# A decoder layer's prologue: w_in blocks kept in SBUF, one table product, norm and K groups inside the attention ticks, casts without gates

**Trace summary.** One profiled execution on the slowest core, in us unless ns is written; L12 is line 12 of the kernel. 1 busy time (PEld: TensorE's weight loads), 2 busy tenths in 40 slices (PEclk: granted clock), 3 DMA queues, 4 the chain that ended last, 5 costly groups with the idle time before them and its releaser, 6 DMA issues.

```text
span 3635.7 us, 70563 instructions; the slowest of 8 cores (3626.8 to 3635.7 us)
## 1 busy us (share of the span) xinstructions
PE 3403.8 (94%) x21814; PEld 1689.2 (46%) x21814; DVE 1694.0 (47%) x3882; ACT 2035.5 (56%) x4020; POOL 155.7 (4%) x290
## 2 busy tenths in 40 slices
PE   4766989999999999999999999999999999999898
PEld 2333444444445445444445545444444445444344
DVE  1333634636454553735555463734545363643432
ACT  2455665666456565666546466566646466664321
POOL 1000000010000000010000000010000000010000
PEclk7877899999999999999999999999999999999999
DMA  9999765535554555545464644645464554544554
GB/s 233 222 166 169 136 154 177 151 119 165 167 178 150 176 144 157 165 131 166 139 208 129 193 137 141 177 131 165 145 197 140 165 158 140 171 124 145 164 170 138
DMA packets 484818, 582.31 MB, mean 160 GB/s; under 512 B 16527, under 2 KB 449103, under 8 KB 484468
## 3 DMA queue, kind: packets, MB, share of 16 engines
q1 hardware_dynamic: 434132, 517.05, 46.2%
q0 software_dynamic: 37856, 48.16, 8.7%
q10 hardware_dynamic: 12480, 12.58, 1.3%
HBM read 553.54 MB, written 61.87 MB: 169 GB/s over the span
## 4 chain that ended last, share of the span: by engine, by line
PE 82%; DMA 6%; ACT 4%; issue 3%; DVE 3%; ACTq 0%; POOL 0%; DVEq 0%; SPq 0%; POOLq 0%
PE ps L1084 24%; PE ps L1038 21%; PE ps L1024 9%; PE ps L1047 8%; PE ps L1194 6%; PE ps L1070 5%; PE ps L1206 4%; DMA s_arena<-w_ada 2%; PE ps L1012 2%; ACT s_on L1401 1%; ACT s_Pt L1422 1%; DMA s_hT<-s_Kt 1%; DMA s_wslot<-wb 1%; DMA s_wslot<-wb_in 1%; DMA s_x<-w_ada 1%
## 5 line engine op out<-in xcount | busy, mean ns | idle before, releaser
L1422 ACT ACTIVATE s_Pt<-ps,s_nbias 128x512 bf16<-128x512 f32 (+3 forms) x1280 | 730.1, 622 | 553.6 <-PE ps L1194 473.3
L1038 PE MATMUL ps<-s_hT,s_wslot 128*128 128x512 bf16 x4096 | 978.7, 381 | 32.4 <-DMA s_wslot<-wb 15.2
L1084 PE MATMUL ps<-s_wslot,s_arena 128*128 128x512 bf16 x4096 | 935.2, 379 | 0.0
L1084 PEld LDWEIGHTS ps<-s_wslot,s_arena 128*128 128x128 bf16 x4096 | 379.9, 98 | 409.6
L1038 PEld LDWEIGHTS ps<-s_hT,s_wslot 128*128 128x128 bf16 x4096 | 371.0, 98 | 426.4 <-issue 59.9
L1704 DVE TENSOR_TENSOR s_arena<-s_arena 128x512 bf16<-128x512 bf16 x512 | 217.5, 425 | 581.4 <-ACT s_arena L1432 573.4
L1432 ACT ACTIVATE s_arena<-ps 128x512 bf16<-128x512 f32 x448 | 266.9, 597 | 315.1 <-PE ps L1038 312.6
L1047 PE MATMUL ps<-s_wslot,s_hT 128*128 128x512 bf16 x1536 | 355.0, 383 | 21.1 <-DMA s_wslot<-wb_in 18.8
L1024 PE MATMUL ps<-s_hT,s_wslot 128*128 128x512 bf16 x1536 | 346.5, 384 | 0.0
L1206 PEld LDWEIGHTS ps<-s_Vn,s_Pt 128*128 128x128 bf16 x4352 | 220.2, 99 | 139.6 <-issue 39.7
L1683 DVE TENSOR_TENSOR s_Pt<-s_Pt,s_Mown 128x256 bf16<-128x256 bf16 (+1 forms) x512 | 129.9, 258 | 330.0 <-ACT s_Pt L1422 316.2
(11 more groups left out here) (188 smaller groups left out, 3194.7 us busy)
## 6 DMA issues: line engine op xcount, KB each, us to landing
s_wslot<-wb SPq DMA_DIRECT2D x256, 1024.0 KB, 5.9
s_wslot<-wb_in SPq DMA_DIRECT2D x93, 1024.0 KB, 6.6
s_R<-x SPq DMA_DIRECT2D x124, 512.0 KB, 7.6
s_wslot<-wb_out SPq DMA_DIRECT2D x32, 1024.0 KB, 7.4
out<-s_x SPq DMA_DIRECT2D x60, 512.0 KB, 4.0
wb<-w_ff POOLq DMA_DIRECT2D x16, 1024.0 KB, 33.9
s_hT<-s_Kt POOLq DMA_DIRECT2D x224, 64.0 KB, 3.5
s_arena<-w_ada SPq DMA_DIRECT2D x4, 2048.0 KB, 25.3
```

The lines of the kernel that those rows point to most:

```text
L1038: mm = e.matmul(ps[k][:, :], lhsT=wv(sl)[:, kc, c0:c0 + 128], rhs=hT[1][:, kc, :], start=(kc == 0), stop=(kc == 7), skip_group_check=True)
L1084: mm = e.matmul(ps[k][:, :], lhsT=uT[:, fc, tt * 128:(tt + 1) * 128], rhs=wv(sl)[:, fl, :], start=(fc == 0), stop=(fc == 31), skip_group_c ...
L1422: e.activation(out=Pt[:, (2 * st + par) % NPT, lo:TB], in_=ps[k][:, lo:TB], func=AF.Exp, bias=nbias[:, h:h + 1], scale=1.0).then_inc(free[ ...
```

**Old kernel.**

| | before |
|---|---|
| time, median of 3 runs | 3648.82 us (3647.68 to 3653.11) |
| profiled execution | 3637.3 us, span of its slowest core 3635.7 us |
| TensorE busy | 3403.8 us (94%) |
| TensorE busy, 0 to 100 us | 48.4 us |
| TensorE busy, 100 to 300 us | 139.0 us |
| TensorE busy, 300 to 400 us | 75.8 us |
| TensorE busy, 400 to 560 us | 143.3 us |
| mean share of the 16 DMA engines, first two slices of 91 us | 90% or more |
| HBM read, written | 553.54 MB, 61.87 MB |

**Computes.**

```python
D_MODEL, BATCH, SEQ, D_FF = 1024, 32, 2048, 4096
c_act = jax.nn.silu(c)
ada = c_act @ w_ada[l] + b_ada[l]                 # 1024 x 6144
shift_a, scale_a, gate_a, shift_m, scale_m, gate_m = jnp.split(ada, 6, axis=-1)
h = modulate(rmsnorm(x, g_mix[l]), shift_a, scale_a)
proj = h @ w_in[l]                                # gq, gk, gv, gr, gg, mq, mk, mv
log_a = jax.nn.log_sigmoid(gg @ w_gla_gate[l] + b_gla_gate[l]) / GLA_TAU
o_gla = gla_mixer(gq, gk, gv, log_a)              # chunked scan
o_gla = rmsnorm(o_gla, g_gla_out) * jax.nn.silu(gr)
o_moba = moba_mixer(mq, mk, mv, rel_bias)         # own block and top 3 of the earlier blocks of 256
y = jnp.concatenate([o_gla, o_moba], axis=-1) @ w_out[l]
x = x + gate_a * y
h = modulate(rmsnorm(x, g_mlp[l]), shift_m, scale_m)
x = x + gate_m * (jnp.square(jax.nn.relu(h @ w_ff1[l])) @ w_ff2[l])
return rmsnorm(x, g_final)
```

**Modification.**

- Six column blocks of w_in are cast from f32 straight into SBUF and stay there for blocks 0 and 1 (three of them for block 2 too); they are stored to `wb_in` from SBUF later. Before, three were cast into slots, three went from HBM to HBM, and all were loaded again for each later block.
- The bias tables of 8 heads come from one pair of products and one small store; a transposing read and four products with a reversed identity make the table in SBUF. Before, each head had its pair of products and a store of 384 KB.
- w_ada slices 0 to 3 each have a buffer; slices 4 to 11 go one after another through one buffer of two halves. Before, there were two buffers in turn.
- Norm, transposes and K groups of blocks 1 and 2 are items in the ticks of blocks 0 and 1, and their x rows are loaded ahead.
- The casts of w_ff1 and w_ff2 are issued in a row after chunk 3 of block 0. Before, 14 of 16 waited for a point of the work each.

```diff
@@ class Plan
-        self.direct = {}
-        self.items += [("aw", 0), ("aw", 1)]
+        self.direct = {sl: ("in", c0) for sl, c0 in enumerate((2064, 1552, 2576, 1024, 512, 0))}
+        self.items.append(("aw", 0))
         for tt in range(NT):
             self.load("xl", 0, tt)
-        self.tab(0)
-        self.tab(1)
...
+        self.items += [("aw", 1), ("aw", 2), ("aw", 3)]
+        for half in range(2):
+            self.bank(("tab", half), 6 + half)
+        self.items.append(("tab",))
...
@@ def front
+            if 0 < n <= LAG:
+                s = 1, 0
+                add(("km", n, T))
+                add(("sqk", n, T))
...
             if n == 0:
-                self.qslot = self.wslot(("in", 1552, 512))
-                self.vslot = self.wslot(("in", 2576, 512))
...
+                for tt in range(NT):
+                    self.load("xl", 1, tt)
+                add(("aw", 4))
...
-            s = self.vslot if n == 0 else self.slot(n, ("in", 2576, 512))
+            s = (2, 0) if n <= LAG else self.slot(n, ("in", 2576, 512))
...
+            if n < LAG:
+                sr, sv = (3, 0), (4, 0)
...
-            s = self.wslot(("in", 0, 512)) if n else sq
+            s = self.wslot(("in", 0, 512)) if n >= LAG else (5, 0)
@@ def ticks (AM_AT = ({6: 4, 24: 5, 44: 6}, {10: 10, 34: 11, 40: 12}))
-            if n < 2 and t == 52:
-                j = 7 + 4 * n
-                self.am(j, 4)
-                self.ada(j - 1, 5)
-            if n == 1 and t == 58:
-                self.ada(11, 5)
+            if n < 2 and t in AM_AT[n]:
+                j = AM_AT[n][t]
+                if j < 12:
+                    self.am(j, 4)
+                if j > 4:
+                    self.ada(j - 1, 5)
...
+            if not prev:
+                if t in (4, 6, 8, 10):
+                    add(("st", n + 1, 0, (t - 4) // 2))
+                if t == 10:
+                    add(("rs", n + 1, 0))
+                if t in (11, 13, 15, 17):
+                    add(("xs", n + 1, 0, (t - 11) // 2))
+                if t == 20:
+                    for tt in range(NT):
+                        self.load("xr" if n else "xl", 0 if n else 2, tt)
+                if t in (26, 29, 32, 35):
+                    self.tp2(n + 1, (t - 26) // 3)
+                if t in (46, 49, 52, 55):
+                    self.take(("K", n + 1, (t - 46) // 3), "F")
+                    add(("K", n + 1, (t - 46) // 3, (0, 0)))
@@ SyncE, table store
-                    e.dma_start(out=A(toep, h * TOEPN, [[LT, 128], [1, LT]]), in_=Gtabs[h % 4]).then_inc(tw[h], 16)
+                    e.dma_start(out=A(toep, 0, [[LT, 8], [1, LT]]), in_=tab8).then_inc(tw, 16)
@@ GpSimd
             cast_to_slot(0)
             e.dma_start(out=wgg[:], in_=w_gd_d.ap().rearrange("(k p) n -> p k n", p=128)).then_inc(wgg_in, 16)
-            slices_in(1)
+            e.wait_ge(ada_in[2], 16)
             cast_to_slot(1)
-            store_slot(0)
+            e.wait_ge(ada_in[3], 32)
             cast_to_slot(2)
...
+            ready(e, ("am", 0))
+            cast_to_slot(3)
+            ready(e, ("am", 3))
+            cast_to_slot(4)
+            e.wait_ge(tw, 16)
+            e.dma_start(out=Mrev, in_=A(toep, 128, [[1, 128], [LT, 8], [1, 256]])).then_inc(tr, 16)
+            cast_to_slot(5)
+            ready(e, ("bo", 0))
+            for sl in range(6):
+                store_slot(sl)
             for i in range(2):
+                ready(e, ("bo", 1 + i))
+                cast_out_cols(i)
+            for i in range(8):
                 if i == 0:
-                    ready(e, ("qk", 0, 3))
...
+                    ready(e, ("bo", 3))
+                cast_ff1(i)
             for i in range(8):
-                if i < 4:
-                    ready(e, ("bo", i))
-                elif i < 7:
-                    ready(e, (("K", "V", "qk")[i - 4], 1, 3))
...
-            for i in range(8):
-                r0, c0 = 1024 * (i % 4), 512 * (i // 4)
-                if i < 4:
-                    ready(e, ("bo", 4 + i))
-                elif i < 6:
-                    ready(e, (("K", "V")[i - 4], 2, 3))
...
+                cast_ff2(i)
```

More of the change, by code:

```diff
@@ L25 @@
 LT = 768
-TOEPN = 128 * LT + 1024
 NPT = 4
@@ L72, in host_consts @@
         cf[32 * (h // 2) + h % 2, 320 + h] = 1.0
-    cb = np.zeros((128, 288), np.float32)
+    cb = np.zeros((128, 416), np.float32)
     cb[:, 0:128] = np.eye(128)
     cb[:, 128:256] = np.where(j <= i, 1.0, 0.0)
+    cb[:, 288:416] = np.eye(128)[::-1]
     cb[0:64, 256] = 1.0
@@ L105, in __init__ @@
         self.at = {}
-        self.wuse = [0] * NW
+        self.wuse = [1] * NW
         self.wnext = 0
@@ L121, in __init__ @@
         self.nfix = 0
-        self.direct = {}
-        self.items += [("aw", 0), ("aw", 1)]
+        self.direct = {sl: ("in", c0) for sl, c0 in enumerate((2064, 1552, 2576, 1024, 512, 0))}
+        self.items.append(("aw", 0))
         for tt in range(NT):
             self.load("xl", 0, tt)
-        self.tab(0)
-        self.tab(1)
[L128 to L146, removed]
+        self.items += [("aw", 1), ("aw", 2), ("aw", 3)]
[3 more added lines that the diff above has]
+        for tt in range(NT):
+            self.items.append(("st", 0, 0, tt))
+        self.items.append(("rs", 0, 0))
+        for tt in range(NT):
+            self.items.append(("xs", 0, 0, tt))
+        for j in range(4):
+            self.bank(("am", j), 4 + j % 2)
+            self.items.append(("am", j))
+            self.bank(("at", j), 6 + j % 2)
+            self.items.append(("at", j))
         for half in range(2):
@@ L192, in group @@
             self.wlast[slot] = key
[L194 to L197, removed]
     def am(self, j, bank=None):
@@ L220, in tp, with tp2 @@
         self.items.append(("tp", g, w, half))
+    def tp2(self, g, kp):
+        for kc in (2 * kp, 2 * kp + 1):
+            self.take(("tp", g, 0, kc), "F")
+        self.items.append(("tp2", g, kp))
     def front(self, n):
@@ L231, in front @@
                 add(("seq", b))
-            s = self.slot(n, ("in", 2064, 512))
-            if n == 0:
-                self.qslot = self.wslot(("in", 1552, 512))
-                self.vslot = self.wslot(("in", 2576, 512))
[L236 to L251, removed]
-                for tt in range(NT):
[L253 to L257, removed]
@@ L258, in front @@
-            if n == 0:
-                sv = self.wslot(("in", 512, 512))
-                add(("aw", 5))
+            self.group("gg", n, 0, None)
+            if 0 < n <= LAG:
+                s = 1, 0
+                add(("km", n, T))
+                add(("sqk", n, T))
+                if prev:
+                    self.early(n, ("out", 0))
+                for i in range(4):
+                    self.group("Q", n, i, s)
+                    if i == 1:
+                        self.gz(n)
+                        add(("gz2", n))
+            else:
+                s = (0, 0) if n == 0 else self.slot(n, ("in", 2064, 512))
+                for i in range(4):
+                    self.group("K", n, i, s)
+                    if f > 0:
+                        add(("fin", f - 1, i))
+                    if i == 1:
+                        self.gz(n)
+                add(("km", n, T))
+                add(("gz2", n))
+                add(("sqk", n, T))
+                s = (1, 0) if n == 0 else self.slot(n, ("in", 1552, 512))
+                if prev and (n, ("out", 0)) not in self.ahead:
+                    self.early(n, ("out", 0))
+                if f > 0:
+                    for tt in range(NT):
+                        add(("so", f - 1, tt))
+                for i in range(4):
+                    self.group("Q", n, i, s)
@@ L265, in front @@
             if n == 1:
-                self.am(8)
-                self.ada(7)
+                self.am(7)
+                self.ada(6)
         if prev and f % self.nblk == 0:
@@ L284, in front @@
         if here:
-            s = self.vslot if n == 0 else self.slot(n, ("in", 2576, 512))
+            s = (2, 0) if n <= LAG else self.slot(n, ("in", 2576, 512))
+            if n == LAG:
+                self.wnext = 3
+                sr = self.wslot(("in", 1024, 512))
+                sv = self.wslot(("in", 512, 512))
             for i in range(4):
@@ L300, in front @@
                         add(("xs", f, 1, tt))
[L301 to L303 removed]
             if n == 1:
[L305 to L306 removed]
+                self.am(8)
+                self.ada(7)
         elif prev:
@@ L341, in front @@
             if n == 0:
-                self.am(6)
-                self.ada(5)
+                for i in range(4):
+                    self.take(("mo", i), "A")
+                    add(("mo", i))
     def kn(self, n):
@@ L448, in ticks @@
                 self.tp(f + 1, 1, (t - 33) // 2, [0, 1, 2, 3])
-            if n + 1 < self.nb:
+            if not prev:
[6 more added lines that the diff above has]
+                if t == 20:
```

(160 more changed lines are left out.)

94 lines of the change are left out of this document (29 added, 65 removed).

**Outcome.** The edit hardly moved the run time (+0.42%).

The changed kernel takes 3663.53 us against 3648.82 us (medians of 7 runs each). The ratio of the changed kernel to the one before is 1.0042, with a 95% interval from 1.0027 to 1.0057: slower by about 15 us, where 75 us less were forecast.

The account below looks back on a forecast made before the run. The prediction took the DMA engines, not TensorE, to set the pace in the kernel's head. Savings of 102 us, less 24 and 3 us given back, made about 75 us off: 3574 us, range 3535 to 3620.

Parts of the forecast that it names:

- 15 us from w_ada slices asked for at once: Start of the kernel: 15 of the 38.6 us waited for w_ada slices before anything can be projected would go.
- 30 us from the table stores and the slice behind them: Prologue: smaller bias table stores, and the w_ada slice that waited 26.9 us behind them, would save 30 us.
- 25 us from x rows and norm moved into the attention: Prologue: x loads, norm and K groups moved into attention stages, where TensorE waits anyway, would save 25 us.
- 32 us from the w_in reload: Prologue: the whole wait for a reload of a w_in block, 31.8 us on the chain, would go.
- FF1 blocks wanted earlier than their casts end, 3 us given back: First FF1 block: wanted some 80 us earlier, its casts ending little earlier; 1 to 5 us lost, 3 in the sum.
- 24 us given back for w_ada slices 4 to 11 passing through one buffer: Single w_ada buffer: slices 8 and 9 wanted within about 15 us of the one before; two waits of about 12 us.
- The forecast's way to a slower kernel: Sixteen casts in one queue delay w_ada slices and third-block K rows; eight slices at 25 us more, near 3670 us; slower 0.05.
- the 99 us off that its other terms give: Prologue: the 102 us of savings on the chain less 3 us for the first FF1 block, without the single-buffer loss.

**Why the prediction was wrong.**

The direction was forecast with a chance of 0.91, and it was wrong: 15 us slower, not 75 us faster. The terms, with what the traces show:

- *15 us from w_ada slices asked for at once:* borne out. Block 0 starts at 66.7 us in place of 81.9.
- *30 us from the table stores and the slice behind them, 25 us from x rows and norm moved into the attention:* the mechanisms were right, the net was not. From the start of block 0 to its last projection took 51 us in place of 84, but block 1 starts only 21 us earlier than before. A wait that was not in the sum took the rest: w_ada slice 5, 44.8 us on the chain, asked for at 129 us right beside six stores of w_in blocks and followed by two casts of w_out, all ahead of the first w_ff1 cast. Without slices 5 to 11 block 1 started at 185.4 us.
- *32 us from the w_in reload:* gone as forecast; no wait for w_in is left in the chain of the prologue.
- *FF1 blocks wanted earlier than their casts end, 3 us given back:* the other way. The wait of 23 us went, since the casts were issued by 313 us; the way from block 2's start to the first FF1 product shrank from 81.3 to 59.4 us. That is not only because block 2 came late: without slices 5 to 11 it started at 317.3 us, and there was no wait for FF1 either.
- *24 us given back for w_ada slices 4 to 11 passing through one buffer:* this is the step that failed, by its size. It was priced as two short waits of 12 us where two products stand close together. TensorE stood still 98.2 us for slices after the first 100 us, in nine waits, where the kernel before has 3.6 us. Each of slices 7 to 10 was on the chain, for 34 to 41 us, and the stretch from block 1 to block 2, which was to shrink by the reload's 32 us and more, grew by 71 us.

The main cause of the measured outcome: w_ada slices, each of which could be asked for only when the one before was used, moved beside sixteen ungated casts that fill the DMA engines (share 1.04 from 200 to 300 us). TensorE's waits for slices after 200 us were 75.8 us with the casts ungated, 29.3 us with them gated, and 6.6 us with them held back until the last slice was used. Without the transfers of slices 5 to 11 (their products then used slice 4 again) the changed kernel took 3557.7 us in place of 3663.5. With the casts gated again it took 0.995 of the kernel before, about 34 us less than the changed kernel. The old prologue with ungated casts took 0.9987. So the missing gates cost time only beside the rest of the change, and the rest wins a little with gates. The gates account for 34 us of a miss of some 90 us. Even with them slices 5, 7 and 11 were on the chain for 43.1, 36.4 and 44.4 us, and TensorE stood still 50.1 us for slices after the first 100 us, twice the 24 us that were forecast.

Why a slice is so slow points to its share of the engines more than to the buffer's round trip. From the issue of its second half, a slice of 2 MB landed in about 10 us when no cast ran, and in 34 to 41 us beside casts. When nobody waited for slices at all but they still moved, they could be issued one every 36 us, hardly faster than the 41 us with the waits, and ScalarE stood in its DMA issues instead (kernel 1.0033 of before). The points of the work at which they are asked for lie 21 us apart when nothing is asked for there. That run had the slices written to HBM, where a half took longer to land (53.9 us in place of 35.7), so how much two buffers would give back in this prologue stays open: no run has them.

The packets of the changed kernel bear on the share: in the first 450 us a packet of the casts' queue took 53.7% x 450 x 16 / 28960 = 0.134 us of an engine, one of ScalarE's queue 13.8% x 450 x 16 / 14672 = 0.068 us. The Trainium skill (DMA: Bandwidth & Descriptors, Queues, rings and completion order) says that each DMA engine takes turns among the queues that have work, packet by packet, a packet there being typically 9 to 17 descriptors. The packets that the trace counts are pieces of about 1 KB. By that rule, if both queues hand over as many such pieces in a turn, the 128 pieces of a slice on each engine, each with a cast's piece beside it, would take an estimated 128 x 0.202 = 26 us; the trace's 34 to 41 us agree in kind and lie above it, and no run here isolates the turn-taking itself.

The forecast's way to a slower kernel did name this: casts in one queue that hold up the slices at every step and the keys of the third block behind them, near 3670 us. It was given 0.05. That its number lies near the measured 3663.5 us is luck, since its terms do not add up to it: eight slices at 25 us more are 200 us, and with the 99 us off that its other terms give (102 - 3) that is 3648.8 - 99 + 200, about 3750 us. The keys were not held up in the changed kernel, whose casts were issued by 313 us, but TensorE waited 51.3 us for them when the casts were held back until 335 us.

**What to carry to other kernels.**

A transfer that is awaited has to be priced at its rate beside whatever else is queued at that time, not at its rate alone, and for a chain of requests of which each needs the one before, that price is paid every time. Ungated bulk transfers did no harm where slices were asked for two ahead (0.9987 of the kernel before) and cost about 34 us where each could be asked for only after the one before; whoever takes away a second buffer should look at the gates in the same step. That the second buffer alone makes the difference is not shown. And holding the bulk back is no cure either when small, urgent transfers are issued behind it on the same queue.

**What was unexpected.**

- Issuing can block: with slices requested faster than they landed, single DMA issues of ScalarE took up to 17.4 us, and with them the activations behind. The kernel before has such a place too: at 269.1 us two issues of ScalarE took 25.3 us.
- The DMA engines were full at 137 GB/s (share 1.04, 200 to 300 us) and full at 208 GB/s (share 1.00, 0 to 100 us) in the same kernel: how much "full" moves was not one number here, with other transfers in the queues.
- With the sixteen casts held back out of the slices' way the kernel took 1.3% more than the one before and 0.8% more than the changed one: TensorE stood 51.3 us in one wait for keys that move in pieces of 64 KB.
